# Expert rows summed by an adding transfer instead of by VectorE, at the change of layers and at the tail of a two-layer diffusion backbone step

## The chip, the core and the metric

The kernel runs on one core of one Trainium2 chip. The metric is the device time of one execution in microseconds (us), lower is better. PE is the matrix engine, DVE the vector engine, ACT the scalar engine, POOL the engine (GpSimd) that also issues its own transfers, SP the engine that issues most loads and stores.

## The reference

Two layers are computed over 640 tokens (128 context tokens and 512 latent tokens) of width 1024, all in float32. What matters here is the end of each layer, a mixture of experts with two experts per token, and the start of the next.

```python
def moe(h, w_router, b_router, w_gate, w_up, w_down):
    ...
    w = w / jnp.sum(w, axis=-1, keepdims=True)
    combine = jnp.sum(jax.nn.one_hot(idx, N_EXPERTS, dtype=jnp.float32) * w[..., None], axis=-2)
    ...
    out = jnp.zeros_like(h)
    for e in range(N_EXPERTS):
        hid = jax.nn.silu(h @ w_gate[e]) * (h @ w_up[e])
        out = out + combine[..., e:e + 1] * (hid @ w_down[e])
    return out

def trunk_layer(x, cond, lp, lam_init, ctx_kv=None):
    sh1, sc1, gt1, sh2, sc2, gt2 = modulation(cond, lp['w_mod'], lp['b_mod'])
    h = rms_norm(x, lp['g_norm1']) * (1 + sc1) + sh1
    da_q, da_k, da_v, na_q, na_k, na_v, g_a, g_b = split_projection(h @ lp['w_in'])
    ...
    x = x + gt1 * mixed
    h2 = rms_norm(x, lp['g_norm2']) * (1 + sc2) + sh2
    x = x + gt2 * moe(h2, lp['w_router'], lp['b_router'], lp['w_gate'], lp['w_up'], lp['w_down'])
    return x, new_ctx
```

## The kernel before

The 640 tokens are five row tiles (NT = 5) of 128 rows and 1024 columns, one tile being 512 KB. Each engine has its own instruction stream, written out by hand, and waits on semaphores that a helper class `Signal` counts. Two queues of transfers matter: the one that SP fills, and the one that POOL fills by itself.

The expert part of a layer runs over tiles of gathered tokens. Each token's two expert results, already weighted, are scattered by POOL (`store_rows`) into `ye_d` in device memory: the first expert's rows in its first half, the second expert's rows in its second half. When the last scatter has landed, SP loads both halves back (`load_back`): for row tile t the first rows go into the buffer `Y1[t]` (y_t_15x in the rows of the instruction order) and the second rows into `Y2[t]`, ten transfers of 512 KB. A row tile is complete when `gathered[t]` has counted its loads: the rows of the residual `x`, Y1 and Y2, and for tile 0 the two gate vectors `gt` too.

DVE then does three passes of 128 x 1024 per row tile: `mix_rows` adds Y2 to Y1, `gate_rows` multiplies by the gate `gt`, and `add_rows` adds the product to x and counts `x_ready`. This happens twice:

- At the change of layers. DVE runs `add_rows(t + 1, ...)` one tile ahead, between the root of tile t (`inverse_root`) and its own half of the normed and turned tile (`head_half`, `head_lo`). ACT squares tile t + 1 (`head_square`), scales it (`head_xn`) and takes the other half (`head_evac`). PE turns each tile (`head_rows_in`) and multiplies it by the first block of the input projection (`project_by_tile`): one unit of tile t, the turning of tile t + 1, then three more units of tile t. ACT copies a finished tile out (`qk_evac`) and DVE sums its squares (`head_sum`) before the root of the tile two further on.
- At the tail. Nothing but the fifteen DVE passes is left, and SP stores each row tile to `y_out` as its `x_ready` comes.

At the start, PE's first matmuls wait for the silu of the condition (`s_cact`), and a later point of PE waits for a cast of a small triangle matrix (`s_tri`).

Of the kernel before, what the change touches and what calls it, by code (L numbers as in the profile page):

```python
# [18 lines left out]
ALU = mybir.AluOpType  # L19
ACT = mybir.ActivationFunctionType  # L20
# [4 lines left out]
P = 128  # L25
D = 1024
DEPTH = 2
NT = 5
# [109 lines left out]
def program(nc, w_stream, w_gu, w_dn, x_in, c_cols, params, b_mod2, vecs, g_norm2, da_kc, da_vc, na_kc, na_vc, na_bias,  # L138
# [3 lines left out]
    with ctx:  # L142
# [14 lines left out]
        def sem(name):  # L157
            return ctx.enter_context(nc.semaphore(name))
# [32 lines left out]
        tri = at("tri", [P, P], BF16)  # L191
# [12 lines left out]
        c_raw = at("c_raw", [P, KC, 2], F32)  # L204
        c_act = at("c_act", [P, KC, 32], F32)
# [57 lines left out]
        tri_f = at("tri_f", [P, P], F32, 48)  # L263
        x = at("x", [P, NT, D], F32, 0)
        gt = at("gt", [P, 2, D], F32, 20)
        Y1 = [at(f"y1_{t}", [P, D], F32, kb) for t, kb in enumerate((36, 74, 78, 82, 86))]
        Y2 = [at(f"y2_{t}", [P, D], F32, 50 + 4 * t) for t in range(NT)]
# [103 lines left out]
        s_zero = sem("zeros_ready")  # L371
        s_cact = sem("silu_c")
# [3 lines left out]
        s_tri = sem("tri_cast")  # L376
# [103 lines left out]
        gathered = [Signal(f"gathered{t}", 5 if t == 0 else 3, 0, 16) for t in range(NT)]  # L480
# [73 lines left out]
        def _(sp):  # L554
# [9 lines left out]
            for l in range(DEPTH):  # L564
# [39 lines left out]
                def load_back(l):  # L604
                    for b in range(2):
                        sp.wait_ge(y_stored[b].sem, y_stored[b].at(l, half[b] - 1))
                    for t in range(NT):
                        for j, dst in enumerate((Y1[t], Y2[t])):
                            r0 = (j * NT + t) * P
                            sp.dma_start(dst[:], ye_d[r0:r0 + P, :]).then_inc(gathered[t].sem, 16)  # L610
# [63 lines left out]
        def _(po):  # L674
# [17 lines left out]
            for l in range(DEPTH):  # L692
# [20 lines left out]

                if l >= 1:
                    po.wait_ge(x_ready.sem, x_ready.at(l - 1, NT - 1))
                    po.dma_start(x_spill, x[:]).then_inc(x_spilled.sem, 16)
# [152 lines left out]

            po.wait_ge(x_parked.sem, x_parked.layer * DEPTH)  # L870
# [6 lines left out]
        def _(act):  # L877
# [3 lines left out]
            act.activation(c_act[:, :, 0:2], c_raw[:], ACT.Silu).then_inc(s_cact, 1)  # L881
# [325 lines left out]
        def _(dve):  # L1207
# [7 lines left out]
            dve.tensor_copy(tri[:], tri_f[:]).then_inc(s_tri, 1)  # L1215
            steps = count()
            for l in range(DEPTH):
# [134 lines left out]
                def mix_rows(l, t):  # L1352
                    dve.wait_ge(gathered[t].sem, gathered[t].at(l, gathered[t].n - 1))
                    after(chained(dve.tensor_tensor(Y1[t][:], Y1[t][:], Y2[t][:], ALU.add)))
# [431 lines left out]
        def _(pe):  # L1786
# [15 lines left out]
            pe.wait_ge(s_cact, 1)  # L1802
# [22 lines left out]
            pe.wait_ge(s_tri, 1)  # L1825
            for l in range(DEPTH):
# [212 lines left out]
                for i, (t, h) in enumerate(DA_UNITS):  # L2039
# [4 lines left out]
                    b = i % 2  # L2044
# [355 lines left out]
```

## Time and profile before

| | us |
|---|---|
| median of 3 runs | 1679.74 |
| lowest and highest run | 1676.73, 1680.09 |
| the profiled execution, its time | 1683.05 |
| the profiled execution, its span in the profile | 1681.3 |
| PE busy | 1556.5 (93% of the span) |
| DVE busy | 899.8 (54%) |
| ACT busy | 700.4 (42%) |
| POOL busy | 297.8 (18%) |

The span goes from the first to the last instruction of the profiled execution; that execution's time is 1.75 us longer than its span. It is also 3.31 us above the median of the runs. Busy shares are averages over the whole program: what a stage is worth is read from that stage.

### The profile page before, as it was taken

Reading aid. Unit: us, or ns where it says so; the run is one execution under the profiler, and the core shown is the slowest. Engines: PE = TensorE matmul, PEld = TensorE weight load, DVE = VectorE, ACT = ScalarE, POOL = GpSimd, SP = SyncE. Lnnn points to the kernel's source line nnn. Section 1 sums busy time; section 2 is a strip of 40 time slices with the busy share of each in tenths; the row PEclk is TensorE's granted clock in tenths of the full one; section 3 lists DMA queues with packets and bytes.
Section 4 is the critical chain, followed back from the end, with each engine's and each line's share of the span. In section 5 each row is a group of like instructions: output and inputs, shape, how many; then the busy total and the mean of one; then the engine's idle time right before and its main releaser. Section 6 shows DMA issues by size and latency. Waiting matters only on the chain.

```text
span 1681.3 us, 21787 instructions
## 1 busy us (share of the span) xinstructions
PE 1556.5 (93%) x8180; PEld 1112.1 (66%) x8180; DVE 899.8 (54%) x1723; ACT 700.4 (42%) x1335; POOL 297.8 (18%) x321
## 2 busy tenths in 40 slices
PE   4999999999999989999879999999999999998992
PEld 2777777677787855554457777777778788554561
DVE  2576664446554753445575656543555656343554
ACT  4543554435522314344553455534454132243550
POOL 1000000011101015555200010000111000354640
PEclk9999999999999989999989999999999999999996
DMA  9541205534366289989635512353346252998747
GB/s 350 203 139 64 70 28 207 173 104 154 120 219 249 112 297 413 420 338 383 232 148 192 194 39 76 119 187 121 118 155 208 88 192 116 344 419 336 274 141 287
DMA packets 92376, 337.55 MB, mean 201 GB/s; under 512 B 20960, under 2 KB 21024, under 8 KB 89328
## 3 DMA queue, kind: packets, MB, share of 16 engines
q1 hardware_dynamic: 53136, 197.68, 32.3%
q0 software_dynamic: 38992, 135.86, 21.5%
q10 hardware_dynamic: 144, 2.62, 0.4%
q8 instruction: 65, 1.06, 0.3%
q14 instruction: 39, 0.32, 0.1%
HBM read 351.22 MB, written 47.35 MB: 237 GB/s over the span
## 4 chain that ended last, share of the span: by engine, by line
PE 83%; DMA 8%; DVE 5%; ACT 2%; issue 1%; SPq 1%; POOL 0%; POOLq 0%; ACTq 0%; DVEq 0%
PE ps L1881 17%; PE ps L1883 17%; PE ps L1882 17%; PE ps L2211 6%; PE ps L1873 5%; DMA gu_b<-w_gu,eidx 4%; PE ps L2260 3%; PE ps L2033 3%; PE ps L2015 2%; PE ps L1840 2%; PE ps L1789 2%; PE ps L2093 2%; PE ps L2194 2%; DMA raw_m<-w_stream 2%; PE ps L2227 2%
## 5 line engine op out<-in xcount | busy, mean ns | idle before, releaser
L1881 PE MATMUL ps<-hi,hT_hi 128*128 128x512 f32 x960 | 393.8, 410 | 5.5 <-ACT o_a L1091 3.0
L1883 PE MATMUL ps<-hi,hT_lo 128*128 128x512 f32 x960 | 377.6, 393 | 0.0
L1882 PE MATMUL ps<-lo,hT_hi 128*128 128x512 f32 x960 | 377.6, 393 | 0.0
L1881 PEld LDWEIGHTS ps<-hi,hT_hi 128*128 128x128 f32 x960 | 182.6, 190 | 63.8 <-issue 20.3
L1883 PEld LDWEIGHTS ps<-hi,hT_lo 128*128 128x128 f32 x960 | 182.0, 190 | 40.1
L1882 PEld LDWEIGHTS ps<-lo,hT_hi 128*128 128x128 f32 x960 | 182.7, 190 | 32.6
L887 ACT ACTIVATE hi<-raw 128x1024 fp32r<-128x1024 f32 x106 | 108.3, 1053 | 135.7 <-DMA raw<-w_stream 135.7
L1233 DVE TENSOR_TENSOR lo<-raw,hi 128x1024 fp32r<-128x1024 f32 x106 | 127.6, 1221 | 63.5 <-ACT hi L887 63.0
L2211 PE MATMUL ps<-gu_a,xT 128*64 128x512 f32 x256 | 120.4, 626 | 15.8 <-DMA gu_b<-w_gu,eidx 15.8
L1712 DVE TENSOR_TENSOR lo<-raw,hi 128x1024 fp32r<-128x1024 f32 x96 | 112.8, 1222 | 39.6 <-ACT hi L1158 39.6
L2211 PE MATMUL ps<-gu_b,xT 128*64 128x512 f32 x256 | 120.5, 627 | 0.0
L1158 ACT ACTIVATE hi<-raw 128x1024 fp32r<-128x1024 f32 x96 | 95.5, 1055 | 5.0 <-PE ps L1883 5.0
L2211 PEld LDWEIGHTS ps<-gu_a,xT 128*64 128x64 f32 x256 | 35.4, 144 | 86.6 <-issue 86.6
L1755 DVE TENSOR_TENSOR hid<-ps,silu_g 128x256 f32<-128x256 f32 x36 | 15.3, 424 | 136.5 <-ACT silu_g L1184 135.8
L1068 ACT ACTIVATE e_da<-ps,neg_m 128x640 f32<-128x640 f32 (+1 forms) x80 | 55.9, 704 | 71.6 <-DVE neg_m L1490 71.5
L1490 DVE TENSOR_REDUCE neg_m<-ps 128x1 f32<-128x640 f32 (+1 forms) x80 | 53.7, 713 | 56.7 <-PE ps L2022 38.3
L1184 ACT ACTIVATE silu_g<-ps 128x256 f32<-128x256 f32 x36 | 13.8, 383 | 143.5 <-PE ps L2211 59.5
L1348 DVE TENSOR_REDUCE ssum<-sq 128x8 f32<-128x512 f32 x40 | 27.3, 685 | 81.0 <-ACT stg L985 81.0
L984 ACT ACTIVATE sq<-ps 128x512 f32<-128x512 f32 x40 | 23.9, 598 | 108.2 <-PE ps L1883 108.2
L924 ACT ACTIVATE pT_na<-ps 128x384 f32<-128x384 f32 (+1 forms) x80 | 31.8, 447 | 78.3 <-PE ps L1873 78.3
L827 POOL DMA_INDIRECT ye_d<-ysb,row_i x36 | 50.7, 1408 | 69.1 <-DVE ysb L1729 59.5
L2260 PE MATMUL ps<-dn_a,hidT 128*64 128x512 f32 x128 | 58.3, 598 | 3.7 <-DMA dn_b<-w_dn,eidx 2.0
(312 smaller groups left out, 2883.5 us busy)
## 6 DMA issues: line engine op xcount, KB each, us to landing
raw<-w_stream SPq DMA_DIRECT2D x112, 512.0 KB, 4.1
raw<-w_gu SPq DMA_DIRECT2D x80, 512.0 KB, 9.6
raw_m<-w_stream SPq DMA_DIRECT2D x68, 512.0 KB, 5.6
raw<-w_dn SPq DMA_DIRECT2D x40, 512.0 KB, 8.5
bias_na<-na_bias POOLq DMA_DIRECT2D x32, 384.0 KB, 3.4
sg<-sg_d POOLq DMA_DIRECT2D x8, 1280.0 KB, 9.6
y<-ye_d SPq DMA_DIRECT2D x20, 512.0 KB, 7.5
raw_p<-w_stream SPq DMA_DIRECT2D x16, 512.0 KB, 15.8
```

Of the source, the lines that this page charges most:

```text
L887: act.activation(hi[s][:], raw[s][:], ACT.Copy).then_inc(is_hi.sem, 1)
L1068: act.activation(e_da[:, i % 2, m, 0:nk], ps_flat[:, m * 1024:m * 1024 + nk], ACT.Exp, bias=neg_m[:, 2 * (i % 2) + m:2 * (i % 2) + m + 1], ...
L1158: act.activation(hi[k][:], raw[w][:], ACT.Copy).then_inc(is_hi.sem, 1)
L1233: dve.tensor_tensor(lo[s][:], raw[s][:], hi[s][:].bitcast(F32), ALU.subtract).then_inc(is_lo.sem, 1)
L1490: dve.tensor_reduce(neg_m[:, c:c + 1], ps_flat[:, m * 1024:m * 1024 + nk], AX.X, ALU.max, negate=True).then_inc(mx_done.sem, 1)
L1712: dve.tensor_tensor(lo[w][:], raw[w][:], hi[k][:].bitcast(F32), ALU.subtract).then_inc(is_lo.sem, 1)
L1873: ins = pe.transpose(ps[:, 5 + n % 2, j * P:(j + 1) * P], src, ident[:])
L1881: pe.matmul(out, w_hi, m_hi, start=first, stop=False)
L1882: pe.matmul(out, w_hi, m_lo, start=False, stop=False)
L1883: return pe.matmul(out, w_lo, m_hi, start=False, stop=last)
L2211: ins = pe.matmul(ps[cs, 0, :], xT[:, kc, cs], pair_gu[q % 2][h][:, kc * 512:(kc + 1) * 512], start=(kc == 0), stop=(kc == KC - 1))
L2260: ins = pe.matmul(ps[cs, 2 + c, :], hidT[:, k, cs], pair_dn[q % 2][h][k][:, c * 512:(c + 1) * 512], start=(k == 0), stop=(k == 1))
```

## The change

For row tiles 1 to 4 SP no longer loads the second expert's rows into Y2. POOL waits until the first rows have landed in Y1 and issues a transfer that reads the second rows and adds them to Y1 (`accum_op=ALU.add`). A new pair of signals, `y_summed`, counts these; the transfer of tile 3 is issued only when that of tile 1 has landed, and that of tile 4 only after that of tile 2. DVE waits for the sum and leaves out its adding pass. Tile 0 stays as it was. To make room for the two signals, `s_cact` and `s_tri` are folded into `s_zero`, so that PE's first matmul waits for the count 4 of it: two clearing writes, the silu and the cast.

```diff
-        gathered = [Signal(f"gathered{t}", 5 if t == 0 else 3, 0, 16) for t in range(NT)]
+        gathered = [Signal(f"gathered{t}", 5 if t == 0 else 2, 0, 16) for t in range(NT)]
+        y_summed = [Signal(f"y_summed{b}", (NT - 1) // 2, 0, 16) for b in range(2)]
...
                     for t in range(NT):
-                        for j, dst in enumerate((Y1[t], Y2[t])):
+                        for j, dst in enumerate((Y1[t], Y2[t])[0:2 if t == 0 else 1]):
                             r0 = (j * NT + t) * P
                             sp.dma_start(dst[:], ye_d[r0:r0 + P, :]).then_inc(gathered[t].sem, 16)
...
+                def sum_rows(l):
+                    for t in range(1, NT):
+                        po.wait_ge(gathered[t].sem, gathered[t].at(l, gathered[t].n - 1))
+                        if t >= 3:
+                            po.wait_ge(y_summed[t % 2].sem, y_summed[t % 2].at(l, (t - 1) // 2 - 1))
+                        r0 = (NT + t) * P
+                        po.dma_start(Y1[t][:], ye_d[r0:r0 + P, :], accum_op=ALU.add).then_inc(y_summed[t % 2].sem, 16)
+
                 if l >= 1:
+                    sum_rows(l - 1)
                     po.wait_ge(x_ready.sem, x_ready.at(l - 1, NT - 1))
                     po.dma_start(x_spill, x[:]).then_inc(x_spilled.sem, 16)
...
+            sum_rows(DEPTH - 1)
...
-            act.activation(c_act[:, :, 0:2], c_raw[:], ACT.Silu).then_inc(s_cact, 1)
+            act.activation(c_act[:, :, 0:2], c_raw[:], ACT.Silu).then_inc(s_zero, 1)
...
-            dve.tensor_copy(tri[:], tri_f[:]).then_inc(s_tri, 1)
+            dve.tensor_copy(tri[:], tri_f[:]).then_inc(s_zero, 1)
...
                 def mix_rows(l, t):
+                    if t >= 1:
+                        dve.wait_ge(gathered[t].sem, gathered[t].at(l, gathered[t].n - 1))
+                        dve.wait_ge(y_summed[t % 2].sem, y_summed[t % 2].at(l, (t - 1) // 2))
+                        return
                     dve.wait_ge(gathered[t].sem, gathered[t].at(l, gathered[t].n - 1))
                     after(chained(dve.tensor_tensor(Y1[t][:], Y1[t][:], Y2[t][:], ALU.add)))
...
-            pe.wait_ge(s_cact, 1)
+            pe.wait_ge(s_zero, 4)
...
-            pe.wait_ge(s_tri, 1)
+            pe.wait_ge(s_zero, 4)
```

On DVE at the change of layers, this is the order before, from the root of tile 0 to its own half of tile 0's turned rows (y_1 is Y1 of tile 1, and y_1_157 is its Y2).

```order
L1324 TENSOR_TENSOR nr<-nr,n_114 128x1 [waits dve_chain]
L1354 TENSOR_TENSOR y_1_152<-y_1_152,y_1_157 128x1024 [waits gathered1]
L1358 TENSOR_TENSOR y_1_152<-y_1_152,gt 128x1024 [waits dve_chain]
L1362 TENSOR_TENSOR x<-x,y_1_152 128x1024 [waits dve_chain]
L1334 TENSOR_SCALAR y_0_151<-ps,mT 128x128 [waits hx_done,mt_ready]
```

And this is the order of the changed kernel at the same place.

```order
L1333 TENSOR_TENSOR nr<-nr,n_114 128x1 [waits dve_chain]
L1371 TENSOR_TENSOR y_1_152<-y_1_152,gt 128x1024 [waits y_summed1,gathered1]
L1375 TENSOR_TENSOR x<-x,y_1_152 128x1024 [waits dve_chain]
L1343 TENSOR_SCALAR y_0_151<-ps,mT 128x128 [waits hx_done,mt_ready]
```

One pass is gone, and the pass that multiplies by the gate now waits for the adding transfer. The same holds for tiles 2 to 4, and for the four tiles at the tail.

On POOL at the same change of layers, the changed kernel has four transfers between the last scatter of expert rows and the store of x.

```order
L835 DMA ye_d<-ysb_93,row_i 1280x1024 [waits y_dve,y_act]
L719 DMA y_1_152<-ye_d 128x1024 [waits gathered1]
L719 DMA y_2_153<-ye_d 128x1024 [waits gathered2]
L719 DMA y_3_154<-ye_d 128x1024 [waits y_summed1,gathered3]
L719 DMA y_4_155<-ye_d 128x1024 [waits y_summed0,gathered4]
L724 DMA x_spill<-x 128x5120 [waits x_ready]
```

In the kernel before the last scatter is followed at once by the store of x. At the tail the same four stand ahead of POOL's end. On SP the ten loads of `load_back` become six: Y1 and Y2 of tile 0, then Y1 of tiles 1 to 4.

## Rows read from the trace of the kernel before

**Rows 1.** The page's part 4: shares of the chain that ended last, by engine.

```profile
PE 83%; DMA 8%; DVE 5%; ACT 2%; issue 1%; SPq 1%; POOL 0%; POOLq 0%; ACTq 0%; DVEq 0%
```

**Rows 2.** The chain that ended last, tail: start us, us, engine, tile, line.

```profile
1655.44 4.42 DMA y<-ye_d
1659.88 1.24 DVE y L1354
...
1663.62 1.15 DVE y L1354
...
1677.02 1.23 DVE x L1362
```

**Rows 3.** Groups of instructions on DVE: count, busy us, mean ns, idle before.

```profile
L1354 DVE TENSOR_TENSOR y<-y,y 128x1024 f32<-128x1024 f32 x10 | 12.2, 1220 | 10.5 <-DMA y<-ye_d 10.5
```

**Rows 4.** Timeline of SP's issues, tail: third, fifth and tenth load, last store.

```profile
1655.93 0.43 SPq L610 DMA_DIRECT2D y<-ye_d  x1
...
1656.88 0.71 SPq L610 DMA_DIRECT2D y<-ye_d  x1
...
1659.67 0.44 SPq L610 DMA_DIRECT2D y<-ye_d  x1
...
1678.27 0.33 SPq L669 DMA_DIRECT2D y_out<-x  x1
```

**Rows 5.** Issue to landing (us, last column) of those four transfers, each alone in its window.

```profile
y<-ye_d SPq DMA_DIRECT2D x1, 512.0 KB, 5.2
...
y<-ye_d SPq DMA_DIRECT2D x1, 512.0 KB, 6.9
...
y<-ye_d SPq DMA_DIRECT2D x1, 512.0 KB, 11.4
...
y_out<-x SPq DMA_DIRECT2D x1, 512.0 KB, 2.6
```

**Rows 6.** Transfers that POOL issues, median us from issue to landing over the program.

```profile
h_d<-hrow POOLq DMA_DIRECT2D x10, 512.0 KB, 2.9
...
x_spill<-x POOLq DMA_DIRECT2D x1, 2560.0 KB, 7.8
...
mod_d<-modrow POOLq DMA_DIRECT2D x8, 8.0 KB, 2.4
```

**Rows 7.** Timeline of DVE at the change of layers: start us, us.

```profile
849.24 1.22 DVE L1354 TENSOR_TENSOR y<-y,y 128x1024 f32<-128x1024 f32 x1
850.49 1.22 DVE L1358 TENSOR_TENSOR y<-y,gt 128x1024 f32<-128x1024 f32 x1
...
852.89 1.36 DVE L1334 TENSOR_SCALAR y<-ps,mT 128x128 f32<-128x128 f32 x4
...
857.13 1.22 DVE L1354 TENSOR_TENSOR y<-y,y 128x1024 f32<-128x1024 f32 x1
```

**Rows 8.** Timeline of ACT at the change of layers.

```profile
852.79 0.63 ACT L969 ACTIVATE hT_hi<-y 128x512 fp32r<-128x512 f32 x1
854.29 0.63 ACT L971 ACTIVATE hT_hi<-y 128x512 fp32r<-128x512 f32 x1 [0.87 <-DVE y L1334]
...
864.19 0.58 ACT L984 ACTIVATE sq<-ps 128x512 f32<-128x512 f32 x1
```

**Rows 9.** Timeline of PE at the change of layers.

```profile
855.70 0.50 PE L1881 MATMUL ps<-hi,hT_hi 128*128 128x512 f32 x1 [1.88 <-DVE hT_lo L1343]
...
863.26 0.39 PE L1883 MATMUL ps<-hi,hT_lo 128*128 128x512 f32 x1
...
867.92 1.64 PE L1799 MATMUL ps<-ident,y 128*128 128x128 f32 x8 [2.65 <-ACT y L959]
...
878.52 1.97 PE L1799 MATMUL ps<-ident,y 128*128 128x128 f32 x8 [2.42 <-ACT y L959]
```

**Rows 10.** Issue to landing of Y1 of tile 1 (issued 839.0) and both raw_m.

```profile
y<-ye_d SPq DMA_DIRECT2D x1, 512.0 KB, 6.0
...
raw_m<-w_stream SPq DMA_DIRECT2D x1, 512.0 KB, 11.9
...
raw_m<-w_stream SPq DMA_DIRECT2D x1, 512.0 KB, 12.7
```

**Rows 11.** Timeline of the start: DVE's cast and PE's first matmuls.

```profile
16.23 0.22 DVE L1215 CAST tri<-tri_f 128x128 bf16<-128x128 f32 x1
...
19.08 3.25 PE L1809 MATMUL ps<-raw_p,c_act 128*32 128x512 f32 x16 [19.08 <-DMA raw_p<-w_stream]
```

More of the change, by code:

```diff
@@ L371, in program @@
         s_zero = sem("zeros_ready")
-        s_cact = sem("silu_c")
         s_cond = sem("cond_loaded")
@@ L375, in program @@
         p_used = sem("p_used")
-        s_tri = sem("tri_cast")
         s_modini = sem("mod_bias")
```

## The prediction

> **What bounds the kernel now.** I read the chain that ended last first. Over the program it is matrix work [rows 1], but the change touches two short places where it is not. At the tail the chain is one load, then fifteen DVE passes back to back from 1659.88 to 1678.25, then one store [rows 2]. The reader is to see that the second tile's pass follows the first tile's without a gap: a row tile costs 1663.62 - 1659.88 = 3.74 us, and nothing arrives late. So at the tail DVE is the bound, not the loads. Then I read the timelines of DVE, ACT and PE at the change of layers. There DVE's three passes of the next tile stand between the root of a tile and DVE's half of the turned tile [rows 7]. ACT waits 0.87 us for that half, line L1334 [rows 8], and PE waits for it too, 1.88 us idle before 855.70 [rows 9]. From the third tile on, another loop sets the pace: PE to ACT's copy out, DVE's sum of squares, root, ACT's scaling, PE's turning; PE's idle times before 867.92 and 878.52 are both ended by ACT's scaled tile [rows 9]. The adding pass is not in that loop.
>
> **The start.** PE's first matmul now waits for the cast too. The cast ends at 16.23 + 0.22 = 16.45, and PE starts at 19.08 because its weights land then [rows 11]. The cover is 2.6 us, so this costs nothing; if the small constants landed later than 19.08, it would cost the difference.
>
> **What goes.** Four DVE passes of 1.22 us at each place [rows 3], and four of ten loads. At the tail that is at most 4 x 1.22 = 4.9 us; a tile then costs two passes, 2.44 us.
>
> **What comes.** Four adding transfers, each only issued when the first rows have landed. No transfer of this size that adds is in the trace. The nearest rows: a plain 512 KB transfer of POOL's takes 2.9 us from issue to landing, one of 2560 KB takes 7.8, so 512 KB of movement cost (7.8 - 2.9) / 4 = 1.23 us [rows 6]. An adding transfer of 8 KB takes 2.4 us [rows 6], which is nearly all fixed cost. Alone, the adding transfer therefore takes 2.9 us if adding costs nothing at all, about 2.4 + 1.25 = 3.7 if only the fixed part is that of the small one, and 2.4 + 2.5 = 4.9 if its movement is twice as slow, since it reads two places for each write. Call the movement w times a plain one. I take w = 1.5, midway between 1 and 2: the small adding row is nearest in kind and shows no slow movement, but with 8 KB it could hardly show any. Both ends stay in the range, and a w above 2 cannot be excluded.
>
> **The tail, step by step.** SP's third and fifth loads are issued at 1655.93 and 1656.88 and land 5.2 and 6.9 us later, at 1661.1 and 1663.8 [rows 4, 5]; so a load lands every 1.3 us, and in the changed kernel Y1 of tiles 1, 2, 3 and 4 land at about 1661.1, 1662.5, 1663.8 and 1665.1.
> - Tile 1's adding transfer is issued at 1661.1. It shares the engines with SP's loads of tiles 2 to 4, of which about 1.4 us of movement is left. At w = 1.5 it lands after 2.4 + 1.9 + 1.4 = 5.7 us, at 1666.8. DVE is free for it at 1663.6 [rows 2]: a new stall of 3.2 us.
> - Tile 2's is issued at 1662.5 and moves behind it, beside the store of tile 0: 1.9 + 0.5 later, 1669.2.
> - Tile 3's must wait for tile 1's: 1666.8 + 2.4 + 1.9 = 1671.1.
> - Tile 4's must wait for tile 2's: 1669.2 + 4.3 + about 0.5 beside a store = 1674.0.
> - DVE: tile 1 from 1666.8 to 1669.2, tile 2 to 1671.7, tile 3 to 1674.1, tile 4 to 1676.6. Before, it ended at 1678.25 [rows 2]. The store of the last tile takes 2.6 us either way [rows 5]. Gain 1.7 us.
>
> The same sum with w = 1: 1666.0, 1667.9, 1669.7, 1672.2, DVE ends at 1675.8, gain 2.5. With w = 2: 1667.2, 1670.3, 1672.8, 1675.9, DVE ends at 1678.3, no gain. With 2.9 us each the transfer lands at 1664.05 and DVE ends at 1673.8, gain 4.4.
>
> **The change of layers.** Y1 of tile 1 is the third load here too, issued at 839.0 and landing at 845.0 [rows 10]. Behind it in SP's queue are now three rows of Y1 and two raw_m, where the two raw_m landed at 855 to 856.5 before [rows 10] and land four transfers sooner now. So the adding transfer shares the engines for its whole movement: 845.0 + 2.4 + 2 x 1.9 is 851.2 at w = 1.5, 849.9 at w = 1, and about 852.2 at w = 2. DVE wants tile 1 at 849.24, and comes out even where the gate pass began before, at 850.49 [rows 7]. On time, this first step gains about 0.9 us and not 1.22, as ACT's own half of tile 0 ends at 853.42 [rows 8] and becomes the next bound. At the second step tile 2 is wanted at 857.13 [rows 7], and its sum has landed by about 854. But that step's gain is mostly lost: the next step of the loop starts with PE's last product of tile 0, at 863.65 [rows 9], and ACT takes it at 864.19 [rows 8] because it was itself late by 0.5. That is all that the second step can give. So here the gain is 1.3 us with sums on time, about 1.0 at w = 1 (lateness 0.7 against 849.24, of which 0.3 is covered by ACT's half), about 0 at w = 1.5 (first step late by 0.6, the 0.5 given back), and a loss of about 1.2 at w = 2. From 867.92 on, the other loop sets the pace and nothing more comes or goes. Behind the four waits in POOL's stream is only the store of x, which waited for the last tile anyway.
>
> **Sum.** w = 1.5: 1.7 + 0 = 1.7 us gained. Against the profiled execution that is 1683.05 - 1.7 = 1681.4; that execution lay 3.3 us above the median, so against the median 1679.74 it is 1678.0. Taken the same way, w = 1 gives 3.5 (1676.2), w = 2 costs 1.2 (1680.9).
>
> **The rivals.**
> - *The sums are always in time* (2.9 us each, or sharing costs less than I think): 4.4 + 1.3 = 5.7 us gained, 1674.0. For it: POOL's plain transfers really move at 1.23 us per 512 KB, and packets of two queues interleave. Against it: even then tile 1's sum is 0.4 us late at the tail.
> - *Twice the movement*, w of 1.8 to 2.5: no change to a small loss, 1680.5 to 1683. For it: an add in flight must read the destination too. The trace has no large one that would show it. By the Trainium skill ("Collectives: The Full Stack", the section on the bandwidth ceiling, why ReduceScatter is half of AllGather) a reducing transfer reads two sources per chunk through the same ring and so moves at half the rate of a copy; no run here shows it yet, and taken as w = 2 it would make the change a loss of 1.2 us, 1680.9.
> - *The adding transfers become the bound of the tail* (slower). They are bound to each other: the third is issued only after the first has landed. At the tail tile 4's sum lands at 1662.3 + 4 x 1.25w plus a landing of about 0.9 and half a us or more of sharing. DVE breaks even at w of about 2; from w = 2.8 on the whole change costs over 3.4 us. At w = 4 the movement of one is 5 us, tile 4 lands at about 1684.5, DVE ends at 1687, 8.7 us late, and at the change of layers tile 1 lands near 856, a further loss of about 5.5: 1694. For it: nothing bounds w from above in this trace, and every one of the four landings is on DVE's path. Against it: the small adding transfer lands as fast as small plain ones.
>
> **How the numbers follow.** The measurement can tell about 0.2%, 3.4 us. Chances: w between 1 and 1.8, my forecast, 0.30 (1676 to 1680.5); sums in time 0.20 (1674 to 1676.5); about twice the movement 0.22 (1680.5 to 1683); transfers the bound 0.28 (1683 to 1694). Faster by over 0.2% is nearly all of "in time" and the edge of w = 1: 0.23. Slower is the last: 0.28. The rest, 0.49, is no change. The range leaves out the upper half of the slow case and a little of the fast one: 1673.5 to 1687. My forecast's own range is 1676 to 1680.5.
>
> **What would show it.** In the changed kernel's profile: the line of `sum_rows` on POOL with 8 issues, and their time to landing, 5 to 6.5 us for tile 1 and 4.3 to 7 for the others by my sum. At the tail DVE's gate pass of tile 1 begins at about +3 us after tile 0's last pass, "<- DMA y<-ye_d", and the last DVE pass ends 21 to 22 us after the first load is issued, where before it ended after 23.2. At the change of layers the turning of tile 2 begins within 0.5 us of where it did, counted from that first load. PE's first matmul still begins at about 19 us behind raw_p. A landing of over 8 us would make me wrong on the slow side, one under 4 on the fast side.

## The result: slower, by half a percent, and both places lose

The changed kernel takes 1688.53 us, median of 6 runs (1683.7 to 1692.68), beside 1679.96 for the kernel before on the same chip (6 runs, 1676.73 to 1682.04). The ratio is 1.0052, with a 95% interval of 1.0032 to 1.0072: slower by 8.6 us, where 1678.0 was forecast. The profiled execution took 1688.49 us, span 1686.7.

The tail first. This is the chain that ended last in the changed kernel, with start, us and step; it answers to [rows 2].

```profile
1655.73 5.58 DMA y<-ye_d
...
1661.60 0.96 POOL y L719
...
1662.90 9.28 DMA y<-ye_d
...
1672.74 8.37 DMA y<-ye_d
...
1681.20 1.24 DVE y L1371
...
1682.46 1.23 DVE x L1375
```

Before, one load stood in this chain and then fifteen DVE passes without a gap. Now three transfers stand in it one behind the other: the load, the sum of tile 2, and the sum of tile 4 that was issued behind it. DVE has only the last two passes. So DVE no longer bounds the tail; the adding transfers do. The timeline of DVE shows what it waits before the gate pass of tiles 1 to 4 (start, us, instruction, idle time before it and what ended it).

```profile
1668.28 1.23 DVE L1371 TENSOR_TENSOR y<-y,gt 128x1024 f32<-128x1024 f32 x1 [4.86 <-DMA y<-ye_d]
...
1672.27 1.23 DVE L1371 TENSOR_TENSOR y<-y,gt 128x1024 f32<-128x1024 f32 x1 [1.50 <-DMA y<-ye_d]
...
1675.35 1.23 DVE L1371 TENSOR_TENSOR y<-y,gt 128x1024 f32<-128x1024 f32 x1 [0.59 <-DMA y<-ye_d]
...
1681.20 1.23 DVE L1371 TENSOR_TENSOR y<-y,gt 128x1024 f32<-128x1024 f32 x1 [3.37 <-DMA y<-ye_d]
```

Four passes of 1.22 us are gone, and four waits have come, 4.86 + 1.50 + 0.59 + 3.37 = 10.3 us. The last pass ends at 1682.46 + 1.23 = 1683.69, which is 28.8 us after the first load is issued (1654.89); before it was 23.2. **The tail loses 5.6 us.**

The adding transfers themselves, each from a window that holds no other issue (last column: us from issue to landing): tiles 1 to 4 at the tail, then tiles 1 to 4 at the change of layers.

```profile
y<-ye_d POOLq DMA_DIRECT2D x1, 512.0 KB, 6.2
...
y<-ye_d POOLq DMA_DIRECT2D x1, 512.0 KB, 9.3
...
y<-ye_d POOLq DMA_DIRECT2D x1, 512.0 KB, 6.9
...
y<-ye_d POOLq DMA_DIRECT2D x1, 512.0 KB, 8.4
...
y<-ye_d POOLq DMA_DIRECT2D x1, 512.0 KB, 9.1
...
y<-ye_d POOLq DMA_DIRECT2D x1, 512.0 KB, 10.3
...
y<-ye_d POOLq DMA_DIRECT2D x1, 512.0 KB, 5.4
...
y<-ye_d POOLq DMA_DIRECT2D x1, 512.0 KB, 5.8
```

Beside these stand 5.2 to 11.4 us for SP's plain loads with others ahead of them [rows 5] and 2.9 for a plain transfer of POOL's [rows 6]. Why they take so long can be read in the queues. The first window below is a stretch of the tail in which only SP's loads move (q1), the second one in which only POOL's adding transfers move (q0), each 1 us long; the last two lines are a window in which both have work. The columns are packets, MB, and the time of the packets as a share of the 16 engines.

```profile
DMA packets 115, 0.41 MB, mean 414 GB/s; under 512 B 14, under 2 KB 14, under 8 KB 115
q1 hardware_dynamic: 115, 0.41, 101.6%
...
DMA packets 47, 0.19 MB, mean 193 GB/s; under 512 B 0, under 2 KB 0, under 8 KB 47
q0 software_dynamic: 47, 0.19, 100.3%
...
q1 hardware_dynamic: 109, 0.39, 96.4%
q0 software_dynamic: 4, 0.01, 6.3%
```

With the engines fully busy both times, plain loads move 414 GB/s and adding transfers 193: 512 KB take 1.27 us the one way and 2.7 us the other, so w is 2.1. (Over 4 us with SP's transfers held back, in an experiment below, the adding rate is 198 GB/s, so 193 is not a chance of one window.) This agrees with what the prediction cites from the Trainium skill ("Collectives: The Full Stack", the section on the bandwidth ceiling): a reducing transfer moves at half the rate of a copy, since it reads two sources. That the second read is the cause here too is argued and not shown; the rate is what the trace shows. The last two lines are from 1679 to 1680. There tile 4's sum, issued at 1672.74 and nearly all moved by 1678.5, gets 4 packets while two stores of SP's get 109, and it lands at 1681.1.

Over the whole tail (1654 to 1687, and before 1655 to 1681.3) the queues show how much work the engines were given: ten loads and five stores before, six loads, five stores and four sums after. After:

```profile
q1 hardware_dynamic: 1584, 5.77, 44.3%
q0 software_dynamic: 720, 2.10, 36.3%
```

Before:

```profile
q1 hardware_dynamic: 2160, 7.87, 77.6%
```

Before it was 0.776 x 26.3 = 20.4 us of all 16 engines. Now it is 0.443 x 33 = 14.6 for SP's transfers and 0.363 x 33 = 12.0 for the four sums: 26.6 us. The bytes are the same, 7.87 MB, but the four transfers that now add, about a quarter of them, cost 12.0 us where they cost about 5.3. The engines' work alone is now longer than the whole tail was before (26.3 us).

Now the change of layers: DVE's gate pass of tile 1, and PE's first product after it has turned tile 0. Before, PE was idle 1.88 us ahead of the same product [rows 9].

```profile
853.57 1.23 DVE L1371 TENSOR_TENSOR y<-y,gt 128x1024 f32<-128x1024 f32 x1 [5.32 <-DMA y<-ye_d]
```

```profile
858.77 0.80 PE L1894 MATMUL ps<-hi,hT_hi 128*128 128x512 f32 x1 [6.04 <-DVE hT_lo L1352]
```

Tile 1's sum lands 9.1 us after its issue at 844.36. DVE waits 5.3 us for it, with its own half of tile 0's turned rows queued behind, and PE waits 6.0 us for that half. The turning of tile 4 begins 54.3 us after the first load is issued, and before 50.9: **the change of layers loses 3.3 us** (54.26 - 50.94). Together the two places lose 8.9 us in the profile, against 8.6 in the medians. That the two agree so closely is partly luck. The spans of the two profiled executions differ by only 5.4 us, so the rest of the program is 3.5 us shorter in the changed kernel's profile; the profiled execution of the kernel before lay 3.3 us above its median.

The loss at this place is clearer at the turning of tile 1. In the five kernels whose change of layers is as before (the kernel before and four of those below) it begins 20.2 to 20.9 us after the first load, and in the five with sums there and nothing held back for them 23.9 to 24.6: a delay of about 4 us. The turning of tile 4 comes 48.7 to 51.6 us after the first load in the former, and 53.9 to 54.5 in the latter. So 3.3 us is one value out of a wide range, and the experiment on PE's clock shows what makes it wide.

### The profile page after: what moved, and what is told of

Same layout as the page of the kernel before. It is cut to its first block, busy times and chain, and to the rows that moved or that the text cites. A ratio compares the mean times of both kernels' runs of the same rounds, so it can differ in the third digit from the quotient of the medians.

```text
span 1686.7 us, 21791 instructions
## 1 busy us (share of the span) xinstructions
PE 1552.1 (92%) x8180; PEld 1109.8 (66%) x8180; DVE 890.9 (53%) x1715; ACT 700.3 (42%) x1335; POOL 304.3 (18%) x329
## 4 chain that ended last, share of the span: by engine, by line
PE 82%; DMA 9%; DVE 4%; issue 2%; ACT 1%; SPq 1%; POOL 0%; POOLq 0%; DVEq 0%; ACTq 0%
PE ps L1894 17%; PE ps L1896 17%; PE ps L1895 17%; PE ps L2224 6%; PE ps L1886 5%; DMA gu_b<-w_gu,eidx 4%; PE ps L2273 3%; PE ps L2046 3%; DMA y<-ye_d 2%; PE ps L2028 2%; PE ps L1853 2%; PE ps L2106 2%; PE ps L2207 2%; PE ps L2240 2%; PE ps L2080 1%
## 5 line engine op out<-in xcount | busy, mean ns | idle before, releaser
L1894 PE MATMUL ps<-hi,hT_hi 128*128 128x512 f32 x960 | 393.7, 410 | 10.2 <-DVE hT_lo L1352 6.0
L2224 PE MATMUL ps<-gu_a,xT 128*64 128x512 f32 x256 | 118.8, 619 | 16.3 <-DMA gu_b<-w_gu,eidx 16.3
L933 ACT ACTIVATE pT_na<-ps 128x384 f32<-128x384 f32 (+1 forms) x80 | 31.8, 447 | 76.8 <-PE ps L1886 76.8
```

Source lines behind the costliest of these rows:

```text
L1894: pe.matmul(out, w_hi, m_hi, start=first, stop=False)
L2224: ins = pe.matmul(ps[cs, 0, :], xT[:, kc, cs], pair_gu[q % 2][h][:, kc * 512:(kc + 1) * 512], start=(kc == 0), stop=(kc == KC - 1))
```

## Experiments

The local times below are counted, like those above, from the first load's issue: "tail" is the end of the last DVE pass (before 23.2, after 28.8), "tile 4" the start of its turning at the change of layers (before 50.9, after 54.3). They are from single profiled executions. Where nothing was changed, the tail repeats to 0.1 us (23.2, 23.2 and 23.3 in three kernels). With the sums in it and nothing else altered there, it is 28.8 in the changed kernel and 27.6, 28.6 and 29.8 in three of those below, so a difference of 1 us between two tails with sums can be chance. Ratios are against the kernel before on the same chip.

**One place alone.** In the first kernel the tail is as before and the change of layers as in the changed kernel; in the second the other way round.

```diff
-                        for j, dst in enumerate((Y1[t], Y2[t])[0:2 if t == 0 else 1]):
+                        for j, dst in enumerate((Y1[t], Y2[t])[0:1 if t >= 1 and l == 0 else 2]):
...
-            sum_rows(DEPTH - 1)
```

> Adding transfers at the change of layers only, the tail as in the kernel before. Theory (both places lose, each for itself): about 3 us slower than before (the changed kernel's first turned tiles of layer 1 start 3.2 us later after the last scatter than before), and the tail's last VectorE pass ends 23.2 us after the first load of expert rows, as before. Rival (the loss at the change of layers is swallowed later, since PE is the bound of the layer behind it): within 1 us of before.

> Adding transfers at the tail only. Theory: about 5.5 us slower than before, the last VectorE pass ends 28 to 29 us after the first load (before 23.2, changed kernel 28.8). Together with the run with the change of layers only this adds up to the whole 8.6 us. Rival (something else in the change, such as the merged semaphores at the start, costs some of it): the two sum to clearly less than 8.6.

Change of layers alone: 1681.35 us, ratio 1.0015 (1.0000 to 1.0029), tile 4 at 54.5, tail 23.2. Tail alone: 1684.82 us, ratio 1.0031 (1.0015 to 1.0046), tail 27.6, tile 4 at 51.6. The two add up to 0.46%, 7.7 us of the 8.6. The tail loses by itself. The loss of the change of layers is at the edge of what the time can tell, as its interval begins at 1.0000; it is the profile, with tile 1 turned 4 us late, that shows it.

**The wait of tile 3 on tile 1, and of tile 4 on tile 2, taken away.** Tiles 3 and 4 count into signals of their own, so all four transfers are issued as soon as their first rows have landed.

```diff
-                        if t >= 3:
-                            po.wait_ge(y_summed[t % 2].sem, y_summed[t % 2].at(l, (t - 1) // 2 - 1))
...
-                        po.dma_start(Y1[t][:], ye_d[r0:r0 + P, :], accum_op=ALU.add).then_inc(y_summed[t % 2].sem, 16)
+                        po.dma_start(Y1[t][:], ye_d[r0:r0 + P, :], accum_op=ALU.add).then_inc(summed(l, t)[0], 16)
```

> The changed kernel, but each adding transfer has a semaphore of its own (two that are idle by then), so that tile 3 and 4 are issued as soon as their first rows have landed. Theory A (the movement at half rate is the bound, but every wait of one adding transfer for another adds some 2 us in which the adding queue is empty): the last VectorE pass at the tail ends 24 to 26 us after the first load instead of 28.8, 3 to 4 us faster than the changed kernel, still not faster than before. Rival B (the adding queue is busy all the time anyway, and only its rate counts): 28 us or more, no change. The change of layers is as slow as in the changed kernel by both, since tile 1 is what is late there; by B's reading of sharing it gets slower, as four adds are in flight.

1684.73 us, ratio 1.0030 (1.0016 to 1.0044); tail 25.6, tile 4 at 53.9. The landings at the tail are 6.6, 9.0, 10.3 and 12.3 us after the issues at 1664.93, 1666.21, 1667.44 and 1668.73, that is at 1671.5, 1675.2, 1677.7 and 1681.0. The first row is DVE's timeline of tile 2, the second of tile 4:

```profile
1675.33 1.23 DVE L1374 TENSOR_TENSOR y<-y,gt 128x1024 f32<-128x1024 f32 x1 [0.83 <-DMA y<-ye_d]
...
1681.15 1.23 DVE L1374 TENSOR_TENSOR y<-y,gt 128x1024 f32<-128x1024 f32 x1 [0.88 <-DMA y<-ye_d]
```

The waits in POOL's stream cost 28.8 - 25.6 = 3.2 us at the tail (2.0 to 4.2, if the four tails with the waits are taken) and almost nothing at the change of layers, where tile 1's sum is the one that is late. But with the waits gone the sums still land 2.5 to 3.7 us apart, where a DVE step takes 2.4. One sum is 2.7 us of movement, so the rate of adding is a floor under it.

**Plain transfers in place of adding ones.** The four transfers copy the second rows over the first ones, so the first expert's rows of tiles 1 to 4 are left out of the result.

```diff
-                        po.dma_start(Y1[t][:], ye_d[r0:r0 + P, :], accum_op=ALU.add).then_inc(y_summed[t % 2].sem, 16)
+                        po.dma_start(Y1[t][:], ye_d[r0:r0 + P, :]).then_inc(y_summed[t % 2].sem, 16)
```

> The changed kernel with the same waits and the same four transfers per place, but as plain copies of the second rows over the first ones (the first expert's rows of tiles 1 to 4 are left out of the result). Theory A (the adding itself halves the rate): the transfers land in 3 to 5 us instead of 5.4 to 10.3, the last VectorE pass at the tail ends 19 to 21 us after the first load, and the kernel is 4 to 6 us faster than before. Rival C (issue by POOL behind a wait, and sharing the engines with SP's loads and stores, is what is slow): landings of 5 to 8 us remain, and the time is at or above before.

1683.91 us, ratio 1.0012 (0.9993 to 1.0032), with runs from 1674.22 to 1688.15: not to be told from the kernel before. Tail 26.5, tile 4 at 54.5. This refuted what I then held, that the adding by itself is the loss and plain copies would be 4 to 6 us faster than before. Tail tiles 1 to 4 land 6.5, 7.4, 4.3 and 7.3 us after issue, tile 1 at the change of layers 6.9 after. Issuing late, behind waits and beside SP's transfers, costs 3.3 us at the tail with plain copies too. At the change of layers tile 1's turning is 1.6 us late, and 1.9 us more come right behind it: the stretch from there to tile 2's turning (columns: start and end, us, PE busy with its instructions, granted clock, DMA share, GB/s) took 11.4 us at a granted clock of 0.78, where before it took 9.5.

```profile
856.90:868.30 11.40, 8.97 (x33) 0.78 0.01 1
```

So at the change of layers a lateness is not simply carried on; the clock adds to it or takes from it, and the experiment on PE, at the end, asks about that.

**SP's transfers out of the way.** The stores of all tiles wait for the last tile at the tail, and the two raw_m loads wait for tile 1's sum at the change of layers; once with adding transfers, once with plain ones (with the first expert's rows left out as above).

```diff
+                        if l == 1:
+                            sp.wait_ge(y_summed[1].sem, y_summed[1].at(0, 0))
...
-                sp.wait_ge(x_ready.sem, x_ready.at(DEPTH - 1, t))
+                sp.wait_ge(x_ready.sem, x_ready.at(DEPTH - 1, NT - 1))
```

> The changed kernel, but SP's queue is kept clear of other work while the sums are in flight: at the tail the five stores wait for the last row tile, and at the change of layers the two loads of raw_m wait for tile 1's sum. Theory P (packets of SP's queue go first, and POOL's queue moves only what is left): the sums of tiles 3 and 4 at the tail, which nothing of SP's now disturbs, land 4.5 to 5.5 us after issue (6.9 and 8.4 in the changed kernel), and tile 1's at the change of layers 7 us after issue instead of 9.1; the last VectorE pass at the tail ends 25 to 26.5 us after the first load instead of 28.8. Rival H (only the half rate and fixed cost of adding count, the queues share evenly): tile 3 and 4 still land after 6.5 us and more, and the pass ends at 28 us.

> As the run before, but the four transfers per place are plain copies (the first expert's rows of tiles 1 to 4 are left out of the result). Both theories: with nothing of SP's beside them tiles 3 and 4 land 2.9 us after issue, as a plain POOL transfer did in the kernel before; the difference to the run before is the price of adding alone, 1.3 us per transfer at half rate plus 0.3 us of longer issue. If the difference is under 0.5 us, adding costs nothing and my half rate reading is wrong.

Adding, held: 1686.34 us, ratio 1.0043 (1.0024 to 1.0063, 10 runs); tail 25.6, tile 4 at 51.9. Plain, held: one run, 1683.4 us; tail 22.0, tile 4 at 50.6. The times do not fall, since five stores now stand behind the last pass, and the span ends 33.7 and 30.0 us after the first load instead of 31.8 and 29.5. The local times are what tells. Landings of tiles 3 and 4 at the tail, adding and held:

```profile
y<-ye_d POOLq DMA_DIRECT2D x1, 512.0 KB, 5.5
...
y<-ye_d POOLq DMA_DIRECT2D x1, 512.0 KB, 5.6
```

and plain and held:

```profile
y<-ye_d POOLq DMA_DIRECT2D x1, 512.0 KB, 4.3
...
y<-ye_d POOLq DMA_DIRECT2D x1, 512.0 KB, 4.9
```

With nothing of SP's moving an adding transfer takes 5.5 us: 2.7 of movement and 2.8 of everything else, of which POOL's own issue is 0.85 (0.53 for a plain one). Tile 3's packets begin to move in number only 1.2 us (plain) and 1.4 us (adding) after the issue, even with the engines idle. I had expected 2.9 us for a plain one. With the stores back in between, tile 4's sum takes 8.4 (7.1 to 8.8 in the four tails that differ in nothing else). The tail is now split: 22.0 with plain transfers and free engines; + 3.6 for adding (25.6); + 3.2 for the stores that move in between (28.8). In the other order it is + 4.5 for the stores, with plain transfers (26.5), and + 2.3 for adding: the two work on each other, and neither is the loss alone. At the change of layers tile 1's turning begins 20.4 us after the first load with plain transfers held, which is as before, 21.8 with adding ones, and 24.3 with the two raw_m loads ahead of tile 1's sum.

**The same bytes in two transfers per tile.** Held as above, with 512 columns each.

```diff
+                        for c in range(0, D, 512):
+                            po.dma_start(Y1[t][:, c:c + 512], ye_d[r0:r0 + P, c:c + 512],
+                                         accum_op=ALU.add).then_inc(y_summed[t % 2].sem, 16)
```

> As the run with SP's queue kept clear, each adding transfer cut into two of 128 x 512 (packets of 2 KB instead of 4 KB). If the cost of adding goes by bytes (two places read for one written), tiles 3 and 4 together take the same movement, some 2.5 us per row tile in POOL's queue, and land about 1 us later for the second issue. If it goes by packet (a fixed extra time per packet), the movement doubles to 4 us and more per row tile.

One run, 1687.53 us; tail 27.5 against 25.6 held in one piece. A stretch of 4 us with the engines busy moved this in half rows (first line, 1661 to 1665) and this in whole rows, held (second line, 1663 to 1667):

```profile
q0 software_dynamic: 328, 0.60, 101.8%
...
q0 software_dynamic: 218, 0.79, 102.5%
```

Half rows move 150 GB/s and whole rows 198. Neither of the two expected answers holds. If only bytes counted, the rate would be the same, and if only packets counted, it would be halved. It is a quarter lower, so 512 KB take 3.5 us instead of 2.7, and the second issue costs 0.87 us of POOL per tile on top.

**The stores from ACT's queue** instead of SP's, all else as in the changed kernel.

```diff
-                sp.dma_start(y_out[:, t, :], x[:, t, :]).then_inc(s_out, 16)
+                act.dma_start(y_out[:, t, :], x[:, t, :]).then_inc(s_out, 16)
```

> The changed kernel with the five stores at the tail issued by ACT, which is idle, into its own queue. Rival G (packets of any engine but POOL go ahead of POOL's): the sum of tile 4 again lands 7 to 8.5 us after issue, the last pass ends 28 us or more after the first load. Theory I (it is SP's queue alone that goes ahead, or the order within it): tiles 3 and 4 land in 5.5 to 6.5 us and the pass ends at 26 us.

One run, 1685.8 us; tail 28.6, tile 4's sum lands after 7.2 us, tile 3's after 6.0. In the last half us before the sum lands (1677.5 to 1678, landing at 1678.4) the ACT queue moved 48 packets and POOL's 4. As far as one run can tell, it does not matter whose queue the stores are in.

**Only one or two tiles by an adding transfer, at the tail alone.** Based on the kernel before. The first rows of the added tiles are loaded earlier in SP's order, 0, 1, 4, 2, 3 and 0, 1, 3, 4, 2, so that the sums have time.

```diff
-                    for t in range(NT):
+                    for t in (range(NT) if l == 0 else (0, 1, 4, 2, 3)):
...
+            po.wait_ge(gathered[4].sem, gathered[4].at(DEPTH - 1, 1))
+            r0 = (NT + 4) * P
+            po.dma_start(Y1[4][:], ye_d[r0:r0 + P, :], accum_op=ALU.add).then_inc(s_modini, 16)
```

> The kernel before, with one adding transfer in all: tile 4's at the tail, its first rows loaded as the fifth load. Theory (an adding transfer pays where VectorE comes to it late enough): its sum lands before VectorE wants it at 14.6 us after tile 0's first pass, even if it takes 9 us, and the last pass ends 22.0 us after the first load instead of 23.2; the whole time 1.2 us less than before, too little to be told from no change. Rival (its movement delays tile 3's second rows): VectorE stalls at tile 3 and the pass ends at 23 us or later.

> The kernel before with adding transfers for tiles 3 and 4 at the tail only, their first rows loaded as the fifth and sixth load, each with its own semaphore. Theory: the sum of tile 3 is wanted 11 us after tile 0's first pass and needs 9 to 10 us from its issue behind SP's loads, so it comes out about even; tile 4's waits for the adding queue (2.6 us each at half rate) and for the stores. The last pass ends 21.5 to 23 us after the first load (before 23.2, one tile 22.05): no better than one tile, since each adding transfer saves VectorE 1.22 us and costs the queues 1.3 us more than a load. Rival (what slows the changed kernel is only that tile 1 and 2 come too early): the pass ends 20.8 us after the first load, 2.4 us better than before.

One tile: 1679.41 us, ratio 0.9992 (0.9978 to 1.0006); tail 22.06. DVE's rows of the last two passes:

```profile
1668.18 1.23 DVE L1365 TENSOR_TENSOR y<-y,gt 128x1024 f32<-128x1024 f32 x1
1669.44 1.23 DVE L1369 TENSOR_TENSOR x<-x,y 128x1024 f32<-128x1024 f32 x1
```

There is no wait ahead of them, although the transfer took 10.2 us to land: it was issued at 1657.87, and so landed 0.1 us before DVE wanted it. One pass is saved in the profile, 1.2 us, and that is less than this measurement can tell from nothing.

Two tiles: 1680.93 us, ratio 1.0008 (0.9993 to 1.0023); tail 24.6. DVE waits at tile 2, whose plain second rows are now the last of SP's loads, and at both sums:

```profile
1668.20 1.23 DVE L1362 TENSOR_TENSOR y<-y,y 128x1024 f32<-128x1024 f32 x1 [2.21 <-DMA y<-ye_d]
...
1673.02 1.22 DVE L1366 TENSOR_TENSOR y<-y,gt 128x1024 f32<-128x1024 f32 x1 [1.08 <-DMA y<-ye_d]
...
1675.81 1.23 DVE L1366 TENSOR_TENSOR y<-y,gt 128x1024 f32<-128x1024 f32 x1 [0.30 <-DMA y<-ye_d]
```

I had expected no such wait at tile 2. Its load was the eighth and last, issued at about 1657, and landed near 1668.1. POOL's queue moved one packet before 1667, so the sums did not hold it up. What is left is my own new order of the loads, with the first store beside them. No version of this idea beat the kernel before by more than the measurement can tell.

**The start alone**: s_cact and s_tri folded into s_zero in the kernel before.

```diff
-            pe.wait_ge(s_cact, 1)
+            pe.wait_ge(s_zero, 4)
```

> The kernel before with only the merged semaphores at the start. Both theories: PE's first matmul still starts behind the landing of its weights (raw_p) at 19 to 20 us, 2.6 us or more after the cast, and the time is the same within what can be measured. If it is 1 us or more slower, part of the 8.6 us belongs here.

1681.1 us, ratio 1.0000 (0.9984 to 1.0016). Here the change of layers and the tail are as before. The changed kernel's own rows show why nothing is lost, as [rows 11] did: DVE's cast ends at 16.63, and PE starts when its weights land.

```profile
16.41 0.22 DVE L1224 CAST tri<-tri_f 128x128 bf16<-128x128 f32 x1
```

```profile
20.02 3.64 PE L1822 MATMUL ps<-raw_p,c_act 128*32 128x512 f32 x16 [20.02 <-DMA raw_p<-w_stream]
```

**PE kept busy over its wait.** In the changed kernel PE idles 6.0 us before its first product of tile 0, and runs at the lower clock after it (granted clock 0.50 from 858.7 to 863.7). The stretches between the turnings of two tiles, with the columns of the row in the experiment with plain transfers, in the changed kernel for tiles 0 to 4:

```profile
849.50:861.50 12.00, 5.96 (x24) 0.84 0.96 182
861.50:872.00 10.50, 8.07 (x34) 0.86 0.01 2
872.00:881.00 9.00, 6.58 (x33) 1.00 0.00 0
881.00:891.50 10.50, 8.09 (x32) 0.84 0.58 250
```

To ask whether that lower clock is part of the loss, more of the kernel's idle filler matmuls were put ahead of the wait:

```diff
-                            keep_busy(5, 4)
+                            keep_busy(17, 4)
```

> The changed kernel with twelve more filler matmuls on PE (17 instead of 5) in the wait for tile 0's turned rows at the change of layers, so that PE is not idle for 6 us there. Theory (part of the 3.3 us lost at the change of layers is PE's clock, whose granted clock is 0.50 in the 5 us after that idle time): the matmuls after the wait run at the full clock and the turning of tile 4 starts 51 to 52.5 us after the first load instead of 54.3 (before 50.9), with tile 1's sum as late as in the changed kernel. Rival (the whole loss is the late sum): still 54 us.

1690.34 us (4 runs), ratio 1.0056 (1.0035 to 1.0077); tile 4 at 54.1, tail 29.8. The same stretches:

```profile
851.00:862.50 11.50, 10.04 (x48) 1.00 0.97 196
862.50:871.50 9.00, 6.56 (x32) 1.00 0.01 2
871.50:882.00 10.50, 8.18 (x32) 0.84 0.00 0
882.00:892.70 10.70, 8.16 (x32) 0.84 0.57 245
```

The filler does what it should: the stretch after the wait goes at the full 2.4 GHz and takes 9.0 us. But then the next one takes 10.5, with part of it at 1.2 GHz, where it took 9.0 without filler. The lower clock was moved and not removed, and tile 4 begins only 0.2 us earlier. The loss is nearly all the late sum's: the turning of tile 1 is 4.0 us late without the filler and still 3.6 us late with it.

How much of it is left at tile 4 depends on where the lower clock falls. In the changed kernel the delay is 4.0 us at tile 1, 5.0 at tile 2 (its stretch has part of the lower clock, and takes 10.4 instead of 9.5) and 3.4 at tile 3 (9.0 at full clock, where the profile of the kernel before has 10.6 at 0.84). This happens with no change at all: in the run with only the start changed, the third and fourth stretch both go at full clock and tile 4 is turned 48.7 us after the first load, 2.3 us earlier than in the kernel before.

```profile
868.95:878.41 9.46, 6.80 (x32) 1.00 0.00 0
878.41:887.88 9.47, 6.81 (x32) 0.99 0.65 277
```

These rows show one thing more. At full clock a stretch takes 9.46 us with the adding pass on DVE and 9.0 us without it; at a granted clock of 0.84 it takes 10.6 either way. So the pass is worth almost 0.5 us per tile here where PE runs at full clock and the sum is in time. That is the little that the change gives back.

## Why the prediction was wrong

The part that failed is the tail step by step, in its assumption that POOL's adding transfers share the engines evenly with SP's transfers, at about 0.5 us each, over and above a movement w and a fixed part that were taken too small. By terms, along the two transfers in the chain, tile 2's and tile 4's: from 1662.5 to 1674.0 by the prediction, 11.5 us, and from 1662.90 to 1681.1 in the trace, 18.2 us. The split below is good to about 1 us, as the tail itself varies by that much from profile to profile.

- **The movement w.** Taken as 1.5 "midway between 1 and 2", it is 2.1. Each of the three movements in that stretch (tile 1's ahead of tile 2's, tile 2's, tile 4's) is 2.7 us instead of 1.9: 2.4 us. The row that I weighed against it, an adding transfer of 8 KB [rows 6], could indeed not show it. My rival *twice the movement* had this term right. Its price, 1.2 us in all, fell short because the two terms below were not in it at their size.
- **The fixed part.** Taken as 2.4, it is 2.8 to 3.0: an adding transfer with nothing beside it lands after 5.5 us, a plain one at the same place after 4.3 and not 2.9. Two times 0.5: about 1.0 us. The 2.9 was read from a row of the wrong direction: h_d<-hrow and x_spill<-x [rows 6] store to device memory, and the sums load from it. A plain load of POOL's was on the same page, bias_na<-na_bias, 384 KB in 3.4 us, which with 1.23 us per 512 KB gives 3.7 for 512 KB.
- **The sharing.** The rest, 6.7 - 2.4 - 1.0 = 3.3 us, is put down to SP's stores, to tile 2's and tile 4's sums directly, and to tile 4's through tile 3's, which is delayed ahead of it. Holding the stores gave back 3.2 (28.8 to 25.6), which is near it. I had put 0.5 of sharing on each of tile 2 and tile 4. Taking away the waits in POOL's stream gave back 3.2 as well. Both edits break the same thing, that a sum delayed by a store delays the next issue, so I take them for one term seen twice; a kernel with both edits was not run.
- **The landings.** Tile 1 at the tail lands 6.2 us after issue where 5.7 was forecast, which is close. Tiles 2 to 4 were forecast at 1669.2, 1671.1 and 1674.0, and came at 1672.2, 1675.3 and 1681.1. The prediction's own sign for the slow side, a landing of over 8 us, is met by four of the eight. Its last pass was to end 21 to 22 us after the first load; it ended after 28.8.
- **The change of layers.** Forecast 0, measured a loss of 3.3. I let tile 1's sum share evenly from its issue and land at 851.2. Counted from the first load that is 13.0 us, and it landed after 16.2. It moved nothing until about 849, when the six loads and two raw_m issued ahead of it had nearly passed, and landed at 853.5. With the raw_m held back it landed 7.3 us after its issue instead of 9.1, and tile 1's turning came 2.5 us sooner. DVE's gate pass began 16.3 us after the first load instead of 12.3. That DVE's wait passes to PE was foreseen. That the turning of tile 2 would begin within 0.5 us of where it did was not met, it came 5.0 us later. And "the adding pass is not in that loop" is right only where the clock is low: at full clock a tile takes 9.0 us without the pass and 9.46 with it. The sum had no term for the clock at all, which moves tile 4 by up to 2.9 us between profiles of kernels that are alike at this place (48.7 to 51.6).
- **The start.** Forecast 0, and 0 was measured.
- **The rival that came nearest** is *the adding transfers become the bound of the tail*, 1683 to 1694 with a chance of 0.28: its direction and place are right, the chain of three transfers is what it says, and 1688.5 lies in it. Its condition is wrong. It asked for w of 2.8 or more; w of 2.1 is enough when each transfer is also held up by what SP moves. Its own formula for tile 4's sum gives about 1674 at w = 2.1, where 1681.1 was measured.

One sum that I left out would have given warning in the trace of before: the engines' work. Ten loads and five stores take 20.4 of 26.3 us there. The four that become sums took 5.3 of it; at w = 2 they take twice that, and 25.7 us of engine time hardly fit under a tail that is to become shorter than 26.3 and begins and ends with engines waiting for one transfer. At the w = 1.5 that I took it is 23.1 us, so it would have shown how much hangs on w, and not w itself.

What stays open is how the engines choose between two queues. The Trainium skill ("DMA: Bandwidth & Descriptors", the section on queues, rings and completion order) has each engine take turns between its queues at the granularity of a packet, and a packet there is typically 9 to 17 descriptors. The profile counts 144 packets for a transfer of 512 KB, 9 for each of the 16 engines, so one turn may be an engine's whole share of a transfer, and counts over one us neither confirm this nor refute it. They range widely. In the kernel with one added tile POOL's queue and SP's each moved 36 packets between 1666 and 1667. For the last of tile 4's sum in the changed kernel it was 4 against 109, between 1679 and 1680. At the change of layers tile 1's sum waited 4.7 us for its first packet, where 1.4 was measured with idle engines. It isn't that POOL always yields: tile 0's store, issued at 1663.45, moved nothing between 1665 and 1666 while POOL's queue moved 47 packets. No run here tells a rule of priority from an order of arrival.

## What to carry to other kernels

An adding transfer is not a free vector pass: here it took 5.5 us alone for 512 KB, up to 10.3 in company, and 13.2 with four in flight at once, to save one pass of 1.22 us on DVE. In no run here did it pay by more than the measurement can tell. It cost nothing where its result was wanted ten microseconds after its issue (one tile at the tail, ratio 0.9992). Four at the tail lost 0.3%: there the transfer engines' work grew past the length of the tail. When a change moves work onto transfers, first add up the time of all 16 engines over the stretch, before and after, and only then the order of landings. And look for waits between transfers in the issuing engine's stream: they turn one delayed landing into the next one's delay.

## What the runs showed of the hardware

- An adding transfer from device memory into the core's memory moves at 193 GB/s (198 over 4 us), a plain one at 414, with the engines 100% busy in both.
- POOL spends 0.85 to 0.96 us on issuing an adding transfer of 128 x 1024, and 0.53 to 0.58 on a plain one.
- Halving the rows of an adding transfer lowers its rate by a quarter: 328 packets and 0.60 MB in 4 us instead of 218 and 0.79.
- A transfer that POOL issues with the engines idle moves 1.2 to 1.4 us after its issue. Issued while SP's earlier ones filled the engines, at the change of layers, it moved only when those were nearly through, 4.7 us after (844.36, first packets from 849 on).
- The last 13 of the 144 packets of tile 4's sum took 2.5 us (1678.5 to 1681) beside two stores: 6 of them between 1679 and 1681, while SP's queue moved 194. With the stores held back the whole sum lands in 5.6 us instead of 8.4.
- Without the adding pass a tile of the loop at the change of layers takes 9.0 us at full clock instead of 9.46, and 10.6 at a granted clock of 0.84 with or without it.
